# The first gather of an expert stage, ordered against weight splits and weight loads

## What was changed

A semaphore `g0_out` is raised by GpSimd once it has issued the first gather: it follows the gather in GpSimd's program, on a memset that writes a constant to where it stands already. SyncE waits for it ahead of the second expert's loads. VectorE makes the first low part, waits for `g0_out`, makes the second, then the low part of the first gathered rows, and only then the low parts of pieces 2, 3 and 4; before, it made four low parts, then that of the gathered rows.

```diff
+        g0_out = sem("g0_out")
...
                     rows_of(pool, 0, True)
                     gather(pool, 0, True)
+                    pool.memset(half[:, 0:1], -0.5).then_inc(g0_out, 1)
...
             for q in range(EP):
                 e_load(sp, 0, q, True)
+            sp.wait_ge(g0_out, 1)
             for b, q in [(1, 0)] + body_pieces(0):
                 e_load(sp, b, q)
...
-            for q in (0, 1, 2, 3):
+            lo(0, 0)
+            vec.wait_ge(g0_out, 1)
+            lo(0, 1)
+            x_lo(0)
+            for q in (2, 3):
                 lo(0, q)
-            x_lo(0)
             lo(0, 4)
             vec.wait_ge(n2_tr, SUPER * 2 * TPS + SEED)
```

## The program it belongs to

```python
h = rmsnorm(x)
proj = h @ w_in
m = sigmoid(z_ret) * (retention(proj) @ w_br_ret) + sigmoid(z_gla) * (gla(proj) @ w_br_gla)
x = x + m @ w_out
h2 = rmsnorm(x)
grp = argmax(h2 @ w_rg + b_rg)                 # top-1 group
top_v, top_i = top_k(le_sel, 2)                # two experts inside it
for each block of tokens of one expert e:
    hid = silu(xb @ w_gate[e]) * (xb @ w_up[e])
    y[tokens] += (hid @ w_down[e]) * weight
x = x + y                                      # then a final rmsnorm
```

## Baseline

| what | value |
|---|---|
| median of three runs | 1564.08 us |
| profiled execution: its time, its span | 1566.09 us, 1564.4 us |
| PE, DVE, ACT, POOL busy | 1428.9 us (91%), 1077.7 (69%), 861.4 (55%), 385.9 (25%) |
| weight pieces of the experts loaded | 193, 1024 KB each, 10.8 us from issue to landing (median) |
| DMA from 897 to 904 us | share 0.89, 323 GB/s |
| DMA from 904 to 912 us | share 0.85, 291 GB/s |
| DMA from 912 to 920 us | share 0.17, 49 GB/s |
| granted TensorE clock, 904 to 912, 912 to 920, 920 to 930 us | 0.50, 0.50, 1.00 of full speed |
| gathers: duration of the issue on GpSimd, 32 of them | 0.954, 2.021, 6.518 us (shortest, median, longest) |

### Its profile

The page is one execution under the profiler, slowest core; times in us unless marked ns, Lnnn a source line. Parts: engine busy times, 40 slices in busy tenths (PEclk is TensorE's granted clock), DMA queues, the critical chain, the costliest instruction groups (busy, mean ns, idle before and its releaser), DMA issues. The chain is left out here.

```text
span 1564.4 us, 24029 instructions
## 1 busy us (share of the span) xinstructions
PE 1428.9 (91%) x7847; PEld 1232.9 (79%) x7847; DVE 1077.7 (69%) x1678; ACT 861.4 (55%) x1197; POOL 385.9 (25%) x487
## 2 busy tenths in 40 slices
PE   5999999999999999999999459899999999999980
PEld 5899999989899998989999337667666766766660
DVE  5686445468565546865554658888889888888853
ACT  4645433465453336645332426677777777777742
POOL 1123122012221511122122222333233233313123
PEclk9999999999999999999999769999999999999995
DMA  6225433243543324432436269999999999999967
GB/s 235 87 98 193 138 122 121 95 151 110 179 125 122 122 83 150 137 132 81 155 122 243 86 219 376 354 379 378 369 374 372 377 379 380 380 372 383 367 193 252
DMA packets 72320, 351.61 MB, mean 225 GB/s; under 512 B 10753, under 2 KB 11410, under 8 KB 47506
## 3 DMA queue, kind: packets, MB, share of 16 engines
q1 hardware_dynamic: 58050, 310.38, 54.0%
q0 software_dynamic: 9824, 25.28, 7.0%
q10 hardware_dynamic: 4368, 14.94, 2.4%
HBM read 322.75 MB, written 28.65 MB: 225 GB/s over the span
## 5 line engine op out<-in xcount | busy, mean ns | idle before, releaser
L447 DVE TENSOR_TENSOR wlo<-est,whi 128x2048 fp32r<-128x2048 f32 x193 | 438.6, 2288 | 76.6 <-ACT whi L443 75.9
L443 ACT ACTIVATE whi<-est 128x2048 fp32r<-128x2048 f32 x193 | 366.3, 1914 | 105.0 <-PE ps L1806 72.8
L940 DVE TENSOR_TENSOR w<-stage,w 128x1024 fp32r<-128x1024 f32 x171 | 219.2, 1308 | 47.9 <-ACT w L651 45.8
L651 ACT ACTIVATE w<-stage 128x1024 fp32r<-128x1024 f32 x171 | 175.2, 1056 | 91.6 <-PE ps L1380 78.0
L1804 PE MATMUL ps<-whi,xT 128*96 128x512 f32 x512 | 205.5, 401 | 12.1 <-DVE xT L1751 11.8
L1806 PE MATMUL ps<-whi,xT 128*96 128x512 f32 x512 | 203.9, 398 | 0.0
L1805 PE MATMUL ps<-wlo,xT 128*96 128x512 f32 x512 | 202.8, 396 | 0.0
L1378 PE MATMUL ps<-w,hT 128*128 128x384 f32 x576 | 199.3, 346 | 2.5 <-DVE w L940 2.5
L1380 PE MATMUL ps<-w,hT 128*128 128x384 f32 x576 | 193.0, 335 | 0.0
L1379 PE MATMUL ps<-w,hT 128*128 128x384 f32 x576 | 192.7, 335 | 0.0
L1378 PE MATMUL ps<-hT,w 128*128 128x384 f32 x408 | 138.3, 339 | 3.6 <-DVE w L940 3.6
(11 more groups left out here) (237 smaller groups left out, 2684.3 us busy)
## 6 DMA issues: line engine op xcount, KB each, us to landing
est<-wexp SPq DMA_DIRECT2D x193, 1024.0 KB, 10.8
stage<-wmix SPq DMA_DIRECT2D x171, 512.0 KB, 3.7
H<-x_all SPq DMA_DIRECT2D x9, 512.0 KB, 8.0
XR<-x_all SPq DMA_DIRECT2D x9, 512.0 KB, 5.4
x_scratch<-XR ACTq DMA_DIRECT2D x9, 512.0 KB, 2.6
h_scratch<-H ACTq DMA_DIRECT2D x9, 512.0 KB, 2.9
cx<-x_scratch SPq DMA_DIRECT2D x9, 512.0 KB, 7.8
y_all<-co ACTq DMA_DIRECT2D x9, 512.0 KB, 6.9
```

The costliest lines, as they stand in the source:

```text
L443: act.activation(whi[q][:], est[q][:], ACT.Copy).then_inc(e_hi[q], 1)
L447: vec.tensor_tensor(wlo[q][:], est[q][:], whi[q][:].bitcast(F32), ALU.subtract).then_inc(e_lo[q], 1)
L651: act.activation(whl[w % 2][0][:, q * PIECE:(q + 1) * PIECE], stage[r % STAGE][:], ACT.Copy)\
L940: vec.tensor_tensor(whl[w % 2][1][o], stage[r % STAGE][:], whl[w % 2][0][o].bitcast(F32), ALU.subtract).then_inc(w_lo, 1)
```

## Forecast, written ahead of the run

Only the first gather was taken to be waited for at the seam; the expert stage, TensorE 386 of 400 us busy and DMA share 1.02, keeps pace. So 1564 less 9 gives 1555 us, range 1551.5 to 1560.

## Timing with the edit

Run time went down by 0.61%.

The changed kernel takes 1555.32 us (median; 1553.32 to 1563.0), the kernel before 1564.08 us: ratio 0.9939, 95% interval 0.9911 to 0.9968, or 8.8 us less by the medians. A split is VectorE's subtraction that makes one low part (`wlo`); the issue is the gather's instruction on GpSimd, and the flight is the time from the end of the issue to the landing of the rows.

What follows compares the result with a forecast made beforehand.

Steps and rivals of the forecast that it cites:

- The issue: First gather's instruction on GpSimd: with VectorE waiting, it should take about 1 us instead of 6.52 us.
- The landing: First gather's rows, ahead of TensorE's first product: forecast to land at 903.4 us, 8.9 us before 912.27.
- quiet gather: Second gather before the change, with hardly another transfer beside it: landed 4.6 us after its issue began.
- 1 us for the overlap: First gather's transfer: estimated 1 us added because the second expert's loads overlap only its tail.
- the gain at the first product: TensorE's first product: rows landing 8.9 us earlier would bring it from 915.45 to near 906.5.
- The moved splits: Three VectorE splits behind the activations' low parts: about 6.7 us at 2.2 us each, costing nothing.
- The later loads: Second expert's loads: start 2 us later or more, but were early, so this costs nothing.
- The feared way to a slower end: Expert stage: DMA engines set pace, later loads push their stream back 2 us, gather gains nothing; 1566 us, slower chance 0.05.
- The pace of the expert stage: Stage behind the seam: keeps its pace, products and load releases start earlier, so the gain reaches the end.

## Review

### Why the prediction was right, and where it was off

**The main cause.** The kernel is 8.8 us faster because the rows of the first gather reach TensorE sooner, at a place where TensorE waited for nothing else; its first product starts 9.8 us sooner. Of that, 5.5 us come from the gather's issue on GpSimd. It fell into a run of four back-to-back splits on VectorE (a split is the subtraction that makes the low part of a weight piece), and they had stretched it from about 1 us to 6.5. Another 4.2 us come from the flight of the rows after the issue, which up to four weight loads of 1 MB, sent out before it, had stretched from 3.7 us to 8.0. With the loads held back and the splits left in place the issue still took 6.53 us at a DMA share of 0.01, the flight 3.69 us, and the kernel 1560.17 us. With the splits held back and SyncE's loads not made to wait, so that one load went out ahead of the gather, the issue took 0.99 us, the flight 4.41 us, and the kernel 1554.83 us.

**The issue.** The forecast took the issue of the first gather down to about 1 us once VectorE waits, and that was right: 0.98 us. The row that it took the figure from was misread, though. It was the second gather's issue in the kernel before, 0.95 us at 915.23, put down to a VectorE "mostly on other work"; but VectorE began two splits 0.09 us after that issue did:

```profile
915.32 4.48 DVE L447 TENSOR_TENSOR wlo<-est,whi 128x2048 fp32r<-128x2048 f32 x2
```

So that row shows an issue that began just ahead of the splits and was not held. That the splits hold an issue was shown by the two kernels that moved one part alone.

The Trainium skill, "SBUF — State Buffer", section "Who interferes with whom", says that a VectorE instruction with two SBUF inputs contends with a GpSimd instruction that reads SBUF; its section "SBUF: two separate sides" says that the one which starts first gets the shared pair of ports for the whole instruction. The trace agrees in kind: the split has two such inputs, the gather reads its list of rows from SBUF and took 6.5 us beside the splits and 1 us without them, and the plain read of the list, which fetches from DRAM, took 0.57 us beside a split of the changed kernel (at 896.17). It differs in length: before the change the issue did not get through at the ends of the first two splits that it met (near 899.0 and 901.2), but ended 0.87 us after the end of the last of the run (903.43). Nor did starting first always help: in the kernel before, an issue that began at 1030.66, 0.19 us ahead of two splits, took 5.50 us. The section "Who interferes with whom" also says that `tensor_tensor`, the operation of a split, was seen not to stall a DMA, and infers a reason for it; these gathers it did hold.

**The landing.** The forecast had the rows land near 903.4 us, 4.6 us for a quiet gather and an estimated 1 us for the overlap with the loads. They landed at 903.62, but that it came so close is luck, through two misses that cancel. The seam came 1.13 us later in that execution, and the 1 us for the overlap was too much: issue and flight together took 4.72 us, hardly more than the 4.6 us of the quiet gather before. So the gain at the first product was forecast at 8.9 us and came out at 9.8.

**The moved splits.** The forecast put their cost at nothing, and that was right. The last two run beside the first products, between which TensorE has no gap up to 920 us; and even when all three were put ahead of the low part of the rows the first product came only 0.93 us later.

**The later loads.** The forecast put the cost of starting the second expert's loads later at nothing too, and that was right for the time. The first of them went out at 900.03 instead of 896.85, the fourth at 911.16 instead of 903.46, and the second expert's products still started 30.47 us after the first split, against 40.02 us before (at 934.57), which keeps 9.55 us of the gain. The feared way to a slower end, a stage paced by its loads and set back with them, did not happen; where the loads alone were held until 905.18, some 8 us later than before, the kernel was faster too.

**The pace of the expert stage.** The forecast counted on the stage behind the seam keeping its pace, so that the whole gain reaches the end. In the profiled execution this step failed. There the span shrank by only 3.1 us: from the first product to the start of the last one it took 616.1 us (906.79 to 1522.88) against 611.1 before (915.45 to 1526.58), at a granted clock of 0.98 against 1.00 between 1100 and 1500 us. So 9.8 us of gain, less 1.1 for the later seam, less 5.0 for the longer stage, leave 3.7 us at the last product. The timed runs speak for the step, as the median moved by 8.8 us; the stage itself was traced in the profiled execution alone.

### What to carry to other kernels

Where an engine waits for a gather, look at how long its issue took beside the other issues of the same line: one of 6.5 us where the shortest take 1 us, ending just behind a run of VectorE work, suggests that this work held it, and moving the work away shows whether it did. Then look at what was put on the DMA engines just before it, and let the one transfer that is waited for go ahead of those that are early. A wait on one engine can do both, if the loads hang on that engine's work: here VectorE's wait alone was worth nearly the whole change.

### What the runs showed of the hardware

The first gather is not the only one that was held. The five traces have 160 gathers between them. Of these 58 took 0.95 to 0.99 us to issue; the other 102 took 1.10 to 6.53 us, and every one of them ended 0.83 to 0.87 us after the end of a split. In the kernel before 24 of 32 were held so, in the changed one 15. What the held ones inside the expert stage cost was not tried.

The issue of a gather isn't held equally by every run of splits. In the changed kernel the second gather's issue met a run of splits too (909.31) and got through at the end of the first split that it waited for, in 2.67 us, though the run went on; so did that of two other kernels, in 1.23 us with VectorE's splits alone held back (908.15) and in 1.39 us with the first rows' low part made after the three splits (908.00). In the kernel before, the first gather's issue had passed two such ends without getting through. What tells these apart was not tried and stays open.

The mean granted clock of the expert stage differs between profiled executions of nearly the same work: between 1100 and 1500 us it was 1.00 in the kernel before and with the second expert's loads alone held back, 0.99 with VectorE's splits alone held back, and 0.98 in the full change and with the first rows' low part made after the three splits. From the first product to the start of the last one these executions took 611.1, 607.0 (911.92 to 1518.87), 614.5 (906.39 to 1520.87), 616.1 and 616.9 us (906.40 to 1523.27), in that order. The three with the lower clock have the longer stage, and TensorE spent more of it at 1.2 GHz, the lower of its two levels; but the first two differ by 4.1 us at the same 1.00, so the clock is not all of it. What sets this off was not isolated. The same three, in which VectorE waits for the first gather's issue, are the ones whose profiled execution was 6 to 8 us above the median of its kernel (1563.0 against 1555.32, 1561.42 against 1554.83, 1563.85 against 1557.71); with the loads alone held back it was 1.4 us below. The medians, which moved by about what was gained at the first product, give no sign of a longer stage.
